# Attention scores take the negated maxima as a row of the queries; rotary parts of the queries added by VectorE; twelve more convolution taps as ScalarE products with adding transfers; sums on VectorE

**Profile.** How to read it: one execution, slowest core, us unless ns; L and a number is a source line. 1 busy time by engine, 2 the same in 40 slices (tenths; PEclk the granted TensorE clock), 3 DMA queues, 4 the chain that set the end, 5 groups by cost and what they waited for, 6 DMA issues and landing times.

```text
span 1100.0 us, 16376 instructions
## 1 busy us (share of the span) xinstructions
PE 1073.5 (98%) x6595; PEld 888.5 (81%) x6595; DVE 773.1 (70%) x1253; ACT 564.5 (51%) x1024; POOL 120.0 (11%) x152
## 2 busy tenths in 40 slices
PE   7999999999999999999999999999999999999997
PEld 4678888888888788888878877888888888888886
DVE  5877888878677847658886788777665656545427
ACT  6576566656333347664467775575444444431211
POOL 0222111122321000100211113000000000000001
PEclk9999999999999999999999999999999999999999
DMA  9753433345255753131332554222232323262202
GB/s 377 273 207 116 154 131 130 124 173 201 96 201 204 289 206 132 36 126 51 91 91 52 130 122 92 77 77 87 106 102 89 112 80 116 77 210 77 89 27 77
DMA packets 26550, 143.23 MB, mean 130 GB/s; under 512 B 3009, under 2 KB 3433, under 8 KB 12650
## 3 DMA queue, kind: packets, MB, share of 16 engines
q1 hardware_dynamic: 19936, 128.46, 32.8%
q0 software_dynamic: 4176, 7.60, 4.0%
q10 hardware_dynamic: 2362, 6.12, 1.7%
HBM read 132.45 MB, written 2.12 MB: 122 GB/s over the span
## 4 chain that ended last, share of the span: by engine, by line
PE 66%; DVE 15%; ACT 8%; DMA 5%; issue 3%; POOL 1%; SPq 0%; DVEq 0%; ACTq 0%
PE PB L185 65%; DMA RAW<-in_wstream 5%; ACT WH L199 3%; DVE RAW L1511 2%; DVE WL L206 2%; DVE AT L234 1%; PE PB L193 1%; DVE CV L214 1%; POOL UPA L206 1%; DVE HB L206 1%; DVE MPH L1511 1%; ACT L200 1%; DVE PX L237 1%; DVE EARLY L1511 1%; ACT HH L199 0%
## 5 line engine op out<-in xcount | busy, mean ns | idle before, releaser
L185 PE MATMUL PB<-HH,WH 128*128 128x512 f32 (+1 forms) x880 | 338.4, 385 | 4.1 <-DVE HL L206 2.0
L185 PE MATMUL PB<-HH,WL 128*128 128x512 f32 (+1 forms) x880 | 332.8, 378 | 0.0
L206 DVE TENSOR_TENSOR WL<-RAW,WH 128x1024 fp32r<-128x1024 f32 (+3 forms) x172 | 196.4, 1148 | 193.6 <-ACT WH L199 193.2
L185 PE MATMUL PB<-HL,WH 128*128 128x512 f32 (+1 forms) x880 | 331.4, 378 | 0.0
L199 ACT ACTIVATE WH<-RAW 128x1024 fp32r<-128x1024 f32 (+3 forms) x172 | 166.6, 976 | 263.6 <-PE PB L185 233.0
L185 PEld LDWEIGHTS PB<-HH,WH 128*128 128x128 f32 x880 | 165.6, 188 | 37.7 <-issue 2.4
L185 PEld LDWEIGHTS PB<-HH,WL 128*128 128x128 f32 x880 | 165.5, 188 | 31.2
L185 PEld LDWEIGHTS PB<-HL,WH 128*128 128x128 f32 x880 | 165.7, 188 | 29.9 <-issue 0.5
L185 PE MATMUL PB<-WL,AH 128*128 128x512 f32 (+1 forms) x198 | 72.4, 366 | 0.0
L185 PE MATMUL PB<-WH,AH 128*128 128x512 f32 (+1 forms) x198 | 72.4, 366 | 0.0
L185 PE MATMUL PB<-WH,AL 128*128 128x512 f32 (+1 forms) x198 | 72.4, 365 | 0.0
(11 more groups left out here) (307 smaller groups left out, 1746.8 us busy)
## 6 DMA issues: line engine op xcount, KB each, us to landing
RAW<-in_wstream SPq DMA_DIRECT2D x101, 1024.0 KB, 4.9
EARLY<-in_wstream SPq DMA_DIRECT2D x7, 1024.0 KB, 13.6
RAW<-in_wstream SPq DMA_DIRECT2D x5, 768.0 KB, 4.2
CV<-DG POOLq DMA_DIRECT2D x15, 256.0 KB, 3.3
TMP<-TMP POOLq DMA_DIRECT2D x14, 256.0 KB, 3.3
RAW<-in_wstream SPq DMA_DIRECT2D x5, 512.0 KB, 3.6
XL<-in_x SPq DMA_DIRECT2D x2, 1024.0 KB, 6.7
HB<-in_x SPq DMA_DIRECT2D x2, 1024.0 KB, 6.2
```

Source lines behind the costliest of these rows:

```text
L185: return self.put(lambda e: e.matmul(o, l, r, start=start, stop=stop, skip_group_check=skip))
L206: return self.put(lambda e: e.tensor_tensor(o, a, b, op))
```

**Old kernel.**

| what | value |
|---|---|
| time, median of 3 (lowest to highest) | 1103.71 us (1102.23 to 1105.08) |
| the profiled execution: its time, its span | 1101.81 us, 1100.0 us |
| TensorE (PE) busy in the span | 1073.5 us (98%), 6595 matmuls |
| VectorE (DVE) busy | 773.1 us (70%), 1253 instructions |
| ScalarE (ACT) busy | 564.5 us (51%), 1024 instructions |
| GpSimd (POOL) busy | 120.0 us (11%), 152 instructions |
| chain of waits that ended last | PE 66%, DVE 15%, ACT 8%, DMA 5%, issue 3%, POOL 1% |
| attention (scores of head 0 to head 7) | about 562 to 676 us of the span |

**Reference program.**

```python
def dwconv(x, w, b):                      # 31 taps over 512 tokens, 512 channels
    k = w.shape[0]
    y = lax.conv_general_dilated(x, w[:, None, :], window_strides=(1,),
                                 padding=[(k // 2, k // 2)],
                                 dimension_numbers=('NWC', 'WIO', 'NWC'),
                                 feature_group_count=x.shape[-1])
    return y + b

def conformer_conv(u, dw_w, dw_b, ln_g, ln_b):
    a, gte = jnp.split(u, 2, axis=-1)
    v = a * jax.nn.sigmoid(gte)
    v = dwconv(v, dw_w, dw_b)
    return jax.nn.silu(layer_norm(v, ln_g, ln_b))

def apply_rope(x, cos, sin):
    half = x.shape[-1] // 2
    x1, x2 = x[..., :half], x[..., half:]
    return jnp.concatenate([x1 * cos - x2 * sin, x2 * cos + x1 * sin], axis=-1)

def attend(q_nope, q_rope, k_nope, k_rope, v):   # 8 heads, 64 + 32 wide; 512 queries, 256 + 512 keys
    s = (jnp.einsum('bqhd,bkhd->bhqk', q_nope, k_nope)
         + jnp.einsum('bqhr,bkr->bhqk', q_rope, k_rope)).astype(jnp.float32) * SOFTMAX_SCALE
    p = jax.nn.softmax(s, axis=-1).astype(v.dtype)
    return jnp.einsum('bhqk,bkhd->bqhd', p, v)

def merge_groups(conv_out, attn_out, w_o, b_o):
    b, n = conv_out.shape[:2]
    cat = jnp.concatenate([conv_out, attn_out.reshape(b, n, N_HEADS * V_DIM)], axis=-1)
    return cat @ w_o + b_o
```

**Change tried.** The keys' rows 96 to 127 become constant: row 96 is one, the others are zero. The queries' row 96 takes the negated maxima: one matmul of ones against DGR makes the row, and ScalarE copies it into the high part of the query tile. The fourth matmul of the score tiles goes, but for the first tile of heads 0, 2, 4, 6 and 7, which keeps it and is followed at once by the matmul for the row; in heads 1, 3 and 5 the row is made ahead of the head, between the two parts of the keys. DGR has one buffer where it had two. As the swapped rotary rows have no place of their own now, VectorE multiplies them apart into QS and adds them to the other rotary rows: three operations for one in `query`.

Groups 0 and 2 of the convolution get 25 taps on VectorE for 31; their last six each are made as ScalarE products (`more_product`) and added by transfers that GpSimd issues (`add_more`), two in each of heads 0 to 5. The remaining taps run one group after another, no longer two in turn. The four sums ahead of `conv_sums` move from GpSimd to VectorE (`norm_sums`), two in head 7 and two behind the last tap. At head 0, the splits of weight blocks and `query_low` stand behind the keys and the first maxima in VectorE's order, and the first maxima of head 1 come one tile later.

The diff, cut to its core:

```diff
-    DGR = [sb(f"DGR{i}", [128, S], F32R, c2) for i in range(2)]
+    DGR = sb("DGR", [128, S], F32R, c2)
+    QS = sb("QS", [128, S], F32, c2)
...
+    def late(h):
+        return h not in (1, 3, 5)
...
         if h > 5:
-            return ((0, 1, 2, 2, 1, 2), (2, 1, 2, 2, 1, 2))[h - 6][t]
+            return ((0, 1, 1, 1, 1, 1), (1, 1, 1, 1, 1, 0))[h - 6][t]
...
+    STEPS = {0: 25, 2: 25, 3: 31}
+    XBUF = [ROWS5[:, 6 * 512:7 * 512], ROWS5[:, 4096 + 6 * 512:4096 + 7 * 512]]
...
-                    two = sorted(left)[:2]
-                    j = two[0] if len(two) == 1 or two[0] != last else two[1]
+                    j = min(left)
                     plan[p].append((j, left[j]))
-                    left[j], last = left[j] + 1, j
-                    if left[j] == 31:
+                    left[j] += 1
+                    if left[j] == STEPS[j]:
...
+    def more_at(h, t):
+        return 2 * h + (t == 5) if h < 6 and t in (1, 5) else None
+    def more_of(n):
+        return 2 * (n // 6), 25 + n % 6
+    def summed(j):
+        return (S_.added[2], ("more", 6 * (j // 2) + 5)) if j in (0, 2) else (S_.v_cv, ("cv", j))
     def square_at(j):
-
-        p = CONV_END[j]
-        at = 48 if p == "end" or j == 3 else 2 if isinstance(p, str) else 6 * p[0] + p[1] + 2
-        return at if at < 44 else None
+        return {0: 22, 2: 39}.get(j)
...
+        g.memset(TMPQ[96:128, :], 0.0).then_inc(S_.g_s, "qzero")
+        g.wait_ge(S_.g_s, "qzero")
...
-        for k in range(2, 31):
+        def add_tap(k):
             g.wait_ge(S_.a_cv, ("prod", k))
             if k > 3:
                 g.wait_ge(S_.added[k % 2], ("tap", k - 2))
             lane, x = LANES[k % 2], product_of(k)
             g.put(lambda e: e.dma_start(lane, x, accum_op=ADD)).then_inc(S_.added[k % 2], ("tap", k), by=16)
-
-        g.wait_ge(S_.p_sm, ("s", 7, 0))
-        for k in (29, 30):
-            g.wait_ge(S_.added[k % 2], ("tap", k))
-        for j in (2, 1):
-            g.wait_ge(S_.v_cv, ("cv", 0))
-            g.wait_ge(S_.v_cv, ("cv", j))
-            g.tt(DG[:, :], DG[:, :] if j < 2 else CV[:, 0, :], CV[:, j, :], ADD).then_inc(S_.g_cv, ("n1", j))
-            g.wait_ge(S_.g_cv)
-        for j in (2, 1):
-            g.wait_ge(S_.a_cv, ("sq", 0))
-            g.wait_ge(S_.a_cv, ("sq", j))
-            g.tt(VP[:, 0, 0:512], VP[:, 0, 0:512], VP[:, j, 0:512], ADD).then_inc(S_.g_cv, ("n2", j))
-            g.wait_ge(S_.g_cv)
+        def add_more(n):
+            j, k = more_of(n)
+            g.wait_ge(S_.a_cv, ("more", n))
+            g.wait_ge(S_.v_cv, ("tap", j, 24))
+            if n:
+                g.wait_ge(S_.added[2], ("more", n - 1))
+            g.put(lambda e: e.dma_start(CV[:, j, :], XBUF[n % 2], accum_op=ADD)).then_inc(S_.added[2], ("more", n), by=16)
+        for k in range(2, 8):
+            add_tap(k)
+        for h in range(8):
+            for t in range(6):
+                if product_at(h, t):
+                    add_tap(product_at(h, t))
+                if more_at(h, t) is not None:
+                    add_more(more_at(h, t))
...
+        a.act(KR[96:128, :], CS[96:128, :], ACTF.Identity, bias=IDN[96:128, 96:97], scale=0.0).then_inc(S_.a_s, "krr")
         a.wait_ge(S_.v_s, ("kr", 1))
-        a.copy(KR[96:128, :], KR[64:96, :]).then_inc(S_.a_s, "krr")
...
         def query_high(h):
-            a.wait_ge(S_.v_ev, ("q", h))
+            a.wait_ge(S_.v_s, ("qr", h))
+            a.wait_ge(S_.g_s, "qzero")
...
             a.copy(QH[h % 3], TMPQ[:, :]).then_inc(S_.a_h, ("q", h))
...
-            if h > 1:
-                a.wait_ge(S_.p_sm, ("s", h - 2, 5))
-            a.act(DGR[h % 2][:, js(j)], IDN[:, :], ACTF.Identity, scale=NM[:, c:c + 1]).then_inc(S_.a_s, ("dgr", h, j))
+            if h:
+                a.wait_ge(S_.p_sm, ("mr", h - 1))
+            a.act(DGR[:, js(j)], IDN[:, :], ACTF.Identity, scale=NM[:, c:c + 1]).then_inc(S_.a_s, ("dgr", h, j))
+        def query_row(h):
+            a.wait_ge(S_.p_sm, ("mr", h))
+            a.copy(QH[h % 3][96:128, :], aux.of(("mr", h))[96:128, :]).then_inc(S_.a_ax, ("mr", h))
+        def more_product(n):
+            j, k = more_of(n)
+            a.wait_ge(S_.v_ev, ("u2", j, 0))
+            if n > 1:
+                a.wait_ge(S_.added[2], ("more", n - 2))
+            else:
+                a.wait_ge(S_.p_blk, 85)
+            a.act(XBUF[n % 2], VP[:, j, k:k + S], ACTF.Identity, scale=col("conv_dw_w_2", 4 * k + j)).then_inc(S_.a_cv, ("more", n))
...
+                if t == 0 and late(h):
+                    query_row(h)
+                if t == 5 and h < 7 and not late(h + 1):
+                    query_row(h + 1)
...
                 if product_at(h, t):
                     tap_product(product_at(h, t))
+                if more_at(h, t) is not None:
+                    more_product(more_at(h, t))
...
+        def norm_sums(j):
+            v.wait_ge(*summed(0))
+            v.wait_ge(*summed(j))
+            v.tt(QS[:, :], QS[:, :] if j < 2 else CV[:, 0, :], CV[:, j, :], ADD).then_inc(S_.v_cv, ("n1", j))
+            v.wait_ge(S_.a_cv, ("sq", 0))
+            v.wait_ge(S_.a_cv, ("sq", j))
+            v.wait_ge(S_.v_cv, ("n1", j))
+            v.tt(VP[:, 0, 0:512], VP[:, 0, 0:512], VP[:, j, 0:512], ADD).then_inc(S_.v_cv, ("n2", j))
...
+            z = main.of(("q", h))
             if h:
                 v.wait_ge(S_.v_h, ("q", h - 1))
-            v.tt(TMPQ[:, :], main.of(("q", h)), CS[:, NCTX:NKEY], MUL).then_inc(S_.v_ev, ("q", h))
+            v.tt(QS[64:96, :], z[96:128, :], CS[96:128, NCTX:NKEY], MUL)
+            v.tt(TMPQ[0:96, :], z[0:96, :], CS[0:96, NCTX:NKEY], MUL).then_inc(S_.v_ev, ("q", h))
+            v.wait_ge(S_.v_ev, ("q", h))
+            v.tt(TMPQ[64:96, :], TMPQ[64:96, :], QS[64:96, :], ADD).then_inc(S_.v_s, ("qr", h))
...
         query(0)
-        split(90)
-        query_low(0)
-        split(91)
         key_low(0)
         key_low(1)
         maxima(0, 0)
         maxima(0, 1)
+        query_low(0)
         maxima(0, 2)
-        split(92)
+        split(90)
         maxima(0, 3)
         query(1)
+        split(91)
+        query_low(1)
+        split(92)
         split(93)
-        query_low(1)
...
-                if t in (0, 2, 3) and h < 7:
-                    maxima(h + 1, (0, 0, 1, 2)[t])
+                if t == (0 if h else 1) and h < 7:
+                    maxima(h + 1, 0)
+                if t in (2, 3) and h < 7:
+                    maxima(h + 1, t - 1)
                 if t == 3 and h < 6:
                     query(h + 2)
                 if t == 4 and h < 7:
                     maxima(h + 1, 3)
                 conv((h, t))
+                if (h, t) == (7, 1):
+                    norm_sums(2)
...
+        def query_row(h):
+            bk = take_aux(("mr", h), 0)
+            pe.wait_ge(S_.a_s, "onesr")
+            pe.wait_ge(S_.a_s, ("dgr", h, 3))
+            pe.mm(bk, ONESR, DGR[:, :], True, True).then_inc(S_.p_sm, ("mr", h))
         def keys(p, at=(None, None)):
             for part, (lo_, hi) in enumerate(((NCTX, NKEY), (0, NCTX))):
+                if p and part:
+                    query_row(2 * p - 1)
...
         def scores(h, t):
             bk = take(("s", h, t), t % 2)
+            direct = t == 0 and late(h)
             pe.wait_ge(S_.v_h, ("q", h))
             pe.wait_ge(S_.v_ev, ("kl", h))
             pe.wait_ge(S_.v_h, ("kr", 2))
-            pe.mm3(bk, KH[h % 3][:, js(t)], KL[h % 3][:, js(t)], QH[h % 3], QL[h % 3], True, False)
-            pe.wait_ge(S_.a_s, "onesr")
-            pe.wait_ge(S_.a_s, ("dgr", h, 3))
-            pe.mm(bk, ONESR, DGR[h % 2][:, :], False, True).then_inc(S_.p_sm, ("s", h, t))
+            if not direct:
+                pe.wait_ge(S_.a_ax, ("mr", h))
+            op = pe.mm3(bk, KH[h % 3][:, js(t)], KL[h % 3][:, js(t)], QH[h % 3], QL[h % 3], True, not direct)
+            if direct:
+                pe.wait_ge(S_.a_s, "onesr")
+                pe.wait_ge(S_.a_s, ("dgr", h, 3))
+                op = pe.mm(bk, ONESR, DGR[:, :], False, True)
+            op.then_inc(S_.p_sm, ("s", h, t))
+            if direct:
+                query_row(h)
...
-                if t in (0, 3) and h < 7:
-                    maxima(h + 1, t)
+                if t in (0 if h else 1, 3) and h < 7:
+                    maxima(h + 1, 3 if t == 3 else 0)
```

More of the change, by code:

```diff
@@ L352, in __init__ @@
         self.g_acc = sem("g_acc")
-        self.g_cv, self.v_cv, self.a_cv = sem("g_cv"), sem("v_cv"), sem("a_cv")
-        self.added = [sem(f"s_added{i}") for i in range(2)]
+        self.v_cv, self.a_cv = sem("v_cv"), sem("a_cv")
+        self.added = [sem(f"s_added{i}") for i in range(3)]
         self.every = [z for z in vars_of(self)]
@@ L361, in vars_of @@
               sems.a_w, sems.v_w, sems.a_ev, sems.v_ev, sems.a_ax, sems.v_ax, sems.a_h, sems.v_h, sems.v_ada,
-              sems.a_s, sems.v_s, sems.g_s, sems.v_st, sems.a_st, sems.g_acc, sems.g_cv, sems.v_cv, sems.a_cv, sems.added):
```

(32 more changed lines are left out.)

**Effect.**

| kernel | median, us | lowest to highest |
|---|---|---|
| before | 1102.97 | 1101.90 to 1105.08 |
| changed | 1115.33 | 1113.23 to 1117.69 |

The account below looks back on a forecast made before the run. TensorE was taken to bound the kernel from head 0's first scores to head 7's last. The terms -8.0 + 1.0 + 1.2 + 2.0 gave about -4 us: 1099.6 us, between 1095.5 and 1104.5.

Parts of the forecast that it names:

- the query: Ahead of head 0: three VectorE operations for one, about 1.4 us more per query tile; about 1 us lost.
- the waits behind the row: Second tile waits for exponential and row copy: 1.2 us lost in head 0, another 2 us over the rest.
- 35 matmuls at 0.23 us: In the score tiles, 48 matmuls adding negated maxima become 13: 8.0 us saved on TensorE's path.
- twelve taps less on VectorE: Twelve taps of about 0.78 us leave VectorE, many from its crowded last heads; no term in the sum.
- ScalarE's 13 us more: Eight row copies near 0.59 us and twelve products near 0.72 us bring ScalarE close to 90% of a shortened stretch.
- The rival: ScalarE and VectorE stop TensorE nearly every head, 1.5 us beyond the count: 1108 us; slower by over 0.3% had chance 0.07.
- the sums: Four sums moved off GpSimd to VectorE: credited with nothing.

**Why the prediction was wrong.**

**The main cause.** The changed kernel took 1115.3 us against 1103.0, where about 1099.6 was forecast. The loss lies in the attention, from the first matmul of the values' tiles ahead of head 0 to the last score tile: 130.5 us for 116.2. Two parts of the change made ScalarE late, and TensorE with it. The two VectorE operations added to each of the eight queries cost 7.4 us: with them left out, and the rotary part with them, the changed kernel took 1107.9 us. The convolution's move (twelve taps to ScalarE products and adding transfers, taps one group after another, sums on VectorE) cost 4.6 us by the medians and 7.6 us of the attention: with it put back the kernel took 1110.7 us; done alone in the kernel before it made 1108.1 us of 1103.6. With both undone the kernel took 1102.8 us, ratio 0.9994 (0.9985 to 1.0004): what was left of the change, the row of maxima, gained nothing.

**Wrong: the query, counted as 1 us ahead of head 0.** It was seen that three operations come for one, 11 us of VectorE's time over the heads, and only head 0 was charged for them. With the convolution as before, they made the attention 6.8 us longer: 1.7 us ahead of head 0's first scores, 2.4 us in head 0 and 2.7 us in the seven other heads. With the convolution moved it was 7.6 us: 2.6, 3.0 and 2.0. So most of it is lost by the start of head 1. There ScalarE waits for the queries themselves: for query 0 it sat idle 3.94 us, where it had been 1.15, and for query 1 it sat idle 1.49 us with the first exponential and the row copy behind it, so that TensorE stood 2.90 us at the second score tile, where 1.2 had been counted; with one operation a query it stood 1.33 us. In heads 0 to 5 the operations also stand ahead of the last maximum of the next head, on which ScalarE's diagonal, two exponentials, a weight split and the row copy hang. The query's step there went from 0.60 to 2.15 us, 1.55 us more against a slack of 0.60 to 1.26 us, and ScalarE's wait for that maximum from 1.31 to 1.98 us to 2.30 or 2.31, by just the difference: 0.3 to 1.0 us a head. With the three operations moved behind the maximum the attention was 3.2 us shorter. This was the largest of the steps that failed.

**Wrong: the waits behind the row, counted as 1.2 us at head 0 and 2 us over the rest.** That 35 matmuls at 0.23 us go, 8.0 us, was right: the trace has 6560 for 6595. But with both other parts undone the attention took 116.0 us for 116.2, so nearly all of the 8.0 us was lost again, not 3.2. The gaps between matmuls rose from 2.1 to 8.1 us; where the rest went was not found. That kernel took 15.5 us for head 0, where the one before took 14.4, and 92.4 us for heads 1 to 7, where it took 93.5 and some 7 us of matmuls had gone.

**Wrong: twelve taps less on VectorE, counted as no cost.** ScalarE's 13 us more were seen as a load near 90%; it was 72% busy after. The cost came by order instead. Five taps that follow one another in one group took 3.90 us, where two groups in turn had taken 3.39, and with this part alone head 0's first scores came 1.4 us later. Transfers that add into memory of the core landed in 3.3 us at best and 9.3 at worst in the run with this part alone; one held ScalarE 3.00 us in head 6, and TensorE 1.67 us in turn. The pieces of this part were not run apart.

**The rival was nearer.** The strongest way to the other side was that ScalarE and VectorE, each 85 to 90% busy, would stop TensorE at nearly every head, 1108 us. TensorE was stopped, for 1.45 to 2.90 us at the second tile of head 0 and at the starts of heads 1, 4, 5 and 6, and the time was 1115.3. But the two engines were 72 and 79% busy, and what the rival named, the lockstep through the row, was not what held the time up in the changed kernel: with the row made but not read by the scores it stayed at 1115.9 us, and TensorE waited a few matmuls later for the same late ScalarE.

**Not counted: the clock.** After its wait of 2.90 us in head 0, TensorE's matmuls started 0.43 us apart and then 0.23 again, by the timeline of the changed kernel:

```profile
573.68 0.55 PE L185 MATMUL PB<-HH,KH 128*128 128x512 f32 x1 [2.90 <-ACT HH L199]
574.02 0.63 PE L185 MATMUL PB<-HL,KH 128*128 128x512 f32 x1
574.45 0.63 PE L185 MATMUL PB<-HH,KL 128*128 128x512 f32 x1
...
577.48 0.39 PE L185 MATMUL PB<-CH,WH 128*128 128x512 f32 x1
577.71 0.39 PE L185 MATMUL PB<-CL,WH 128*128 128x512 f32 x1
```

From 574 to 578 us the granted clock was 0.58: for most of that time TensorE was at the lower of the clock's two levels (1.2 and 2.4 GHz). The Trainium skill tells of this mechanism, in "TensorE: Matmul & The Clock Gate", Part 1, as a gate that follows how busy the engine has been, with full and half rate; the trace agrees, 0.43 against 0.23 us behind an idle time. The timeline has three more such places in the changed kernel, each behind waits of TensorE: at 563.6 us behind waits of 1.05 and 0.74 us, at 652.5 behind one of 1.97, and at 666.2 behind one of 2.19. By the distances between starts at either level, an estimate from these rows, the four places took some 6 us more than at the full clock. That fits the granted clock of 0.95 from 555 to 690 us; it was 1.00 before and with the convolution put back, and 0.99 with one operation a query. So the clock may well be why the whole change costs more than its parts (14.3 us of the attention, against 6.6 for the row with the longer query and 5.1 for the convolution's part), and a piece of what came back when either was undone; how much of it would have been waited for anyway was not separated. It is not a cause of its own: at a clock of 1.00 in both kernels the two added operations cost 6.8 us, and at 0.99 against 1.00 the convolution's move cost 6.9 us.

**Small: the sums.** The forecast had credited their move from GpSimd with nothing. Behind the last scores the kernel gained 0.8 us (426.6 to 425.8 us to the end). In the five kernels that were profiled with the sums on VectorE and the convolution moved this part took 425.7 to 426.0 us, in the three others 426.6 to 427.0.

**What to carry to other kernels.**

An engine that is 79% busy can have no room at the place where its next result is waited for. Before adding work to an off-path engine, look at how long it sat idle just ahead of the result that the others need (0.60 to 1.26 us here) and compare that with what is put in front of it (1.55 us). Look at the start first, where little other work covers a wait: here more than half of the added operations' cost was lost before head 1. Where three engines pass work around in a fixed order, taking away one wait of the bounding engine moves the wait; find which engine is late, and what made it late. A job turned into transfers costs little in busy time but brings their worst landing time (9.3 us here, against 3.3 at best) into an engine's fixed order.

**What the runs showed of the hardware.**

A VectorE operation on 32 partitions of 512 elements took as long as one on 96 or on 128 (682 ns in the kernel before). The groups after, 555 to 690 us:

```profile
L206 DVE TENSOR_TENSOR QS<-PB,CS 32x512 f32<-32x512 f32 x8 | 5.6, 695 | 0.4 <-PE PB L185 0.2
...
L206 DVE TENSOR_TENSOR TMPQ<-PB,CS 96x512 f32<-96x512 f32 x8 | 5.5, 687 | 0.1
L206 DVE TENSOR_TENSOR TMPQ<-TMPQ,QS 32x512 f32<-32x512 f32 x8 | 5.5, 684 | 0.3
```

So to split off 32 rows and add them back is three whole operations, 695, 687 and 684 ns. They also started 0.71 and 0.72 us apart, longer than their own records, where the query's one operation and the tap behind it had started 0.60 apart, overlapping. The Trainium skill, "VectorE: DVE Perf Modes", section "Two Vector instructions with no wait between them", has a rule for this: an instruction whose operand begins in another group of 32 partitions than the last one read or written in that memory starts only when all earlier ones have finished. The first pair agrees with it (output from partition 64, then from 0; 0.71 us), but the second pair has a wait between its two operations as well, and no run here separates the two.

An adding transfer of 256 KB mostly landed in 3.3 to 4.1 us by the medians of its kinds, but the worst took 7.2 us before, 8.7 after and 9.3 with the convolution's part alone.
